# Storing the expert results from ScalarE's own DMA queue instead of GpSimd's

## The chip, the core and the metric

The kernel runs on one core of one Trainium2 chip. A core has TensorE (PE in the profile, with its weight loads as PEld), VectorE (DVE), ScalarE (ACT), GpSimd (POOL) and SyncE (SP), and 16 DMA engines that move data between the chip's memory (HBM) and the on-chip memories. SP, POOL and ACT can issue DMAs. The metric is the time of one execution in microseconds (us). The kernel before takes 3006.18 us, the median of three runs (3002.3 to 3009.66).

## What is computed

One layer of a hybrid decoder over 2048 prompt tokens and 8 x 4 sample tokens (model width 1024): attention and a gated linear recurrence side by side, then a mixture of experts. The change touches the experts alone, which the reference states so:

```python
def expert_block(args):
    toks, e = args
    xb = x_pad[toks]
    hb = jax.nn.silu(xb @ w1[e]) * (xb @ w3[e])
    return hb @ w2[e]
```

Each of 2080 tokens goes to two of 32 experts. `w1` and `w3` are 1024 x 512 per expert, `w2` is 512 x 1024, all float32: 6.29 MB per expert. The two results of a token are weighted by its gates and added, which the kernel does in its last stage.

## The kernel before

A router stage writes every token's row into a table in HBM (`xs_d0`, `xs_d1`, half a row each), sorted by expert. The expert stage then walks 32 experts in a loop written out by expert, with an inner hardware loop over that expert's blocks of 64 rows; the number of blocks is read from `n_blocks` at run time. With this input there are 80 blocks, 1 to 4 per expert. `n` counts blocks over all experts, and every engine keeps its own count. The last stage gathers results from `ys_d` by index.

For block `n` the engines do this, in step by semaphores:

- POOL issues four DMAs of 64 KB that fetch the 64 rows into one of two halves of `x_in` (`load`, L1933 to L1939; the tile is called `rowsP` in the profile), then waits until they have landed, then issues two DMAs of 128 KB that store an earlier result, that of block `n - 2`, from one of two halves of `y` to `ys_d` (`store`, L1941 to L1947).
- ACT turns the landed rows of block `n + 1` into another layout (`landed`, L1963 to L1968; `o_rs` in the profile), and DVE transposes them into `xT` (L2028 to L2030; `o_sq` in the profile).
- PE multiplies `xT` with `w1` and `w3` (`hidden`, L1991 to L1996, 128 matmuls in two halves). ACT takes the sigmoid of each half (`gated`), DVE multiplies and transposes it to `hT` (L2034 to L2039), and PE multiplies with `w2` (`out`, L1998 to L2004, 64 matmuls) into one PSUM bank. Because `out` of the next block needs ACT's next sigmoids, ACT's copy of the bank always comes first.
- ACT copies the bank to `y[n & 1]` (`result`, L1974 to L1977), after a wait for the store that last used this half.
- SP streams the weights of later experts into three slots: `w1` and `w3` (2 MB each, L1909) when `hidden` of the last block three experts ago is done, `w2` (four DMAs of 512 KB, L1918) when its result is in the bank.

Each engine runs its own instructions in order, so a wait on one holds everything behind it on that engine. The semaphore `st` counts stores (16 for each DMA), `in` loads, `cp` copies of landed rows, `y` results in the bank and `ye` results copied. `hold` is a wait and a count that no other step reads. DMAs of POOL go by q0 in the profile (`software_dynamic`), those of SP by q1, those of ACT by q10 (both `hardware_dynamic`).

Before the loop, POOL stores 64 rows of zeros at the start of `ys_d` (L1547 to L1549); behind it, one load of a block that nobody uses and the last two stores.

Of the kernel before, what the change touches and what calls it, by code (L numbers as in the profile page):

```python
# [16 lines left out]
D = 1024  # L17
# [18 lines left out]
G = 64  # L36
STRIPS = 4
Q = P // STRIPS
UNITS = G // Q
XW = UNITS * (D // STRIPS)  # L40
# [27 lines left out]
def ds(start, size):  # L68
    return bass.ds(start, size)
# [27 lines left out]
def in_strips(d, row, u):  # L97

    return d[ds(row + u * Q, Q), :].rearrange("b (s n) -> s b n", n=D // STRIPS)


def hold(eng, sem, value, passed):

    eng.wait_ge(sem, value)
    eng.sem_inc(passed, 1)
# [1317 lines left out]
def router(nc, io, keep, sems, k):  # L1423
# [15 lines left out]
    t1, xT = mid[:, 2 * D:3 * D], mid[:, 3 * D:].rearrange("p (c n) -> p c n", c=KC)  # L1439
# [23 lines left out]
    s = {n: k.sem(f"p6_{n}") for n in (  # L1463
        "wr", "small", "set", "cons",
        "oh", "or", "oT", "fe", "hd", "mm0", "mm1", "ev0", "ev1", "x1", "xs", "xn", "xT", "xe",
        "lg", "lc", "both", "cb", "dst", "gd", "ge")}
# [49 lines left out]
    def gpsimd(pool):  # L1516
        pool.memset(w_r[:, :, NG:8], 0.0).then_inc(s["set"], 1)
        pool.memset(b_r[:, NG:8], -3.0e38).then_inc(s["set"], 1)
        pool.iota(iota_i[:, :], pattern=[[1, NE]], base=0, channel_multiplier=0).then_inc(s["set"], 1)
        pool.memset(heads[:, :], 0.0)  # L1520
        pool.memset(tri[:, :], 1.0)
        pool.memset(onesb[:, :], 1.0)
        pool.memset(lga[:, 0, :], 0.0)
        pool.memset(m8a[:, 0, :], 0.0)
        pool.memset(v8a[:, 0, :], 0.0)
        pool.memset(vfa[:, 0, :], 0.0)
        pool.memset(desta[:, 0, :], 0.0)
        pool.drain()
        for half in range(2):
            pool.memset(heads[64 * half:64 * half + 64, 64 * half:64 * half + 64], 1.0)  # L1530
        pool.drain().then_inc(s["hd"], 1)
        pool.affine_select(out=tri[:, :], in_=tri[:, :], compare_op=ALU.is_gt, fill=0.0, base=0,
                           pattern=[[1, P]], channel_multiplier=-1)
        pool.drain().then_inc(s["set"], 1)

        def scatter(i):
            n = size[i]
            pool.wait_ge(s["xn"], i + 1)
            pool.wait_ge(s["dst"], i + 1)
            for j in range(2):  # L1540
                for half in range(2):
                    pool.indirect_dma_start(out=io[f"xs_d{half}"], out_offset=bass.IndirectOffsetOnAxis(ap=dest_u[0:n, i, j:j + 1], axis=0),
                                            in_=xn[i % 3][0:n, half * 512:half * 512 + 512], in_offset=None).then_inc(s_sc[i % 3], 16)

        for i in range(NTL):
            scatter(i)
        pool.wait_ge(sems["go"], 1)  # L1547
        for u in range(UNITS):
            pool.dma_start(in_strips(io["ys_d"], 0, u), keep["y"][:, 0, 0:D // STRIPS]).then_inc(sems["st"], 16)  # L1549
        for b in range(3):  # L1550
            pool.wait_ge(s_sc[b], 64 * len(range(b, NTL, 3)))

# [279 lines left out]
    def emptied(sp, which):  # L1832
# [11 lines left out]
        else:  # L1844
            for b in range(3):
                sp.wait_ge(s_sc[b], 64 * len(range(b, NTL, 3)))

    return sync, gpsimd, scalar, tensor, vector, emptied


def experts_of(nc, io, keep, sems, k, emptied):
# [10 lines left out]
    xT = keep["o_sq"][:, :, :].rearrange("p c n -> p (c n)").rearrange("p (c u b) -> p c u b", c=KC, u=UNITS)  # L1862
    sg, hid = k.sb("sg7", [P, UNITS, P]), k.sb("hid", [P, UNITS, P])
    hT = k.sb("hT", [P, UNITS, EC, Q])
    y = keep["y"]
    yb, h = keep["banks"][3], [keep["banks"][b] for b in (4, 6)]
    s = {n: k.sem(f"p7_{n}") for n in ("in", "cp", "xT", "h0", "h1", "sg", "hT", "y", "ye", "sp")}
    s["st"] = sems["st"]
    s_w13 = [k.sem(f"p7_w13{i}") for i in range(SLOTS)]
    s_w2 = [k.sem(f"p7_w2{i}") for i in range(SLOTS)]  # L1870
# [2 lines left out]
    def blocks_of(eng, e):  # L1873
        return eng.value_load(keep["n_blocks"][0:1, e:e + 1], min_val=1, max_val=CAP // G - 1)

    def experts(eng, body, before=None):

        count = eng.alloc_register(f"blocks_{eng.engine.name}")
        eng.reg_mov(count, 0)
        for e in range(NE):  # L1880
            blocks = blocks_of(eng, e)
            extra = before(e) if before else None
            with eng.Fori(0, blocks) as b:
                body(eng.snap(count, min_val=0, max_val=MAX_BLOCKS), e, b, extra)
                eng.reg_add(count, count, 1)
        return eng.snap(count, min_val=NE, max_val=MAX_BLOCKS)
# [40 lines left out]
        sp.dma_start(keep["x1_s"], io["x1_d"][SEQ:, :]).then_inc(sems["x1_s"], 16)  # L1927

    def gpsimd(pool):
        pool.nop().then_inc(s["ye"], 2)  # L1930
        pool.nop().then_inc(s["cp"], 2)
        pool.wait_ge(sems["placed"], 1)
        def load(n, row):  # L1933
            hold(pool, s["cp"], n + 1, s["sp"])
            for u in range(UNITS):
                for half in range(2):
                    pool.dma_start(x_in[64 * half:64 * half + 64, ds(n & 1, 1), u * (XW // 2):(u + 1) * (XW // 2)].rearrange("p a n -> p (a n)"),  # L1937
                                   in_strips(io[f"xs_d{half}"], row, u)).then_inc(s["in"], 16)
            hold(pool, s["in"], 64 * n + 64, s["sp"])  # L1939

        def store(n):  # L1941

            hold(pool, s["ye"], n + 1, s["sp"])
            hold(pool, s["st"], 32 * n + 32, s["sp"])
            for u in range(UNITS):
                pool.dma_start(in_strips(io["ys_d"], n * G + G, u),  # L1946
                               y[:, ds(n & 1, 1), u * (XW // 2):(u + 1) * (XW // 2)].rearrange("p a n -> p (a n)")).then_inc(s["st"], 16)  # L1947

        def before(e):
            return pool.value_load(keep["offs"][0:1, e:e + 1], min_val=0, max_val=G)  # L1950

        def body(n, e, b, offs):
            load(n, pool.snap(e * CAP + offs + b * G))
            store(n)

        n = experts(pool, body, before)
        load(n, 0)
        store(n)
        store(n + 1)
        hold(pool, s["st"], 32 * n + 96, s["sp"])  # L1960

    def scalar(act):
        def landed(n):  # L1963

            act.wait_ge(s["in"], 64 * n + 64)
            act.wait_ge(s["xT"], 2 * n + 1)
            act.activation(x_turn[:, :].rearrange("p (u c a) -> p u c a", u=UNITS, c=KC),
                           x_in[:, ds(n & 1, 1), :].rearrange("p z (u a c) -> p (z u) c a", u=UNITS, c=KC), ACT.Copy).then_inc(s["cp"], 1)  # L1968

        def gated(n, u):  # L1970
            act.wait_ge(s[f"h{u}"], n + 1)
            act.activation(sg[:, u, :], h[u][:, 0:P], ACT.Sigmoid).then_inc(s["sg"], 1)  # L1972

        def result(n):  # L1974
            act.wait_ge(s["st"], 32 * n + 64)
            act.wait_ge(s["y"], n + 1)
            act.activation(y[:, ds(n & 1, 1), :].rearrange("p a n -> p (a n)"), yb[:, :], ACT.Copy).then_inc(s["ye"], 1)  # L1977

        def body(n, e, b, extra):
            for u in range(UNITS):  # L1980
                gated(n, u)
            landed(n + 1)
            result(n)

        act.nop().then_inc(s["xT"], 1)
        act.wait_ge(sems["placed"], 1)
        landed(0)
        experts(act, body)

    def tensor(pe):  # L1990
        def hidden(i, u):  # L1991
# [35 lines left out]
    def vector(dve):  # L2027
# [17 lines left out]
        experts(dve, body)  # L2045

    return sync, gpsimd, scalar, tensor, vector


def router_experts_phase(nc, io, keep, sems):  # L2050

    with ExitStack() as stack:
# [3 lines left out]
        sems["st"] = k.sem("p7_st")  # L2056
        route_sync, route_gpsimd, route_scalar, route_tensor, route_vector, emptied = router(nc, io, keep, sems, k)
        expert_sync, expert_gpsimd, expert_scalar, expert_tensor, expert_vector = experts_of(nc, io, keep, sems, k, emptied)
        with nc.Block() as block:

# [229 lines left out]
```

## Time and profile before

| What | Value |
|---|---|
| median of three runs | 3006.18 us |
| the profiled execution | 3003.26 us, its span 3001.8 us |
| PE busy | 2644.7 us (88%) |
| DVE busy | 1380.3 us (46%) |
| ACT busy | 1051.2 us (35%) |
| POOL busy | 647.7 us (22%) |
| mean granted PE clock | 0.949 |
| expert stage | about 1844 to 2906 us of the span |

The span runs from the first to the last instruction of the profiled execution. An engine's busy time does not hold waits, branches and, on SP and ACT, the issue of DMAs. The granted clock is a share of 2.4 GHz: 1.0 is that level and 0.5 is 1.2 GHz. A wait is listed with the engine that waits, the line, and what ended it.

### The profile page before, as it was taken

How to read it: one execution, taken by the hardware profiler on the slowest of the kernel's cores; microseconds unless marked ns; L12 is line 12 of the kernel's file. 1: busy time of each engine (PE TensorE's matmuls, PEld its weight loads, DVE VectorE, ACT ScalarE, POOL GpSimd, SP SyncE). 2: the span in 40 equal slices, each digit the busy share in tenths (PEclk: the TensorE clock that was granted, in tenths of full speed). 3: DMA queues.
4: the chain of work that ended last, by engine and by line, in shares of the span. 5: the costliest groups of instructions: out<-in, count | busy, mean ns of one | idle time of the engine just before them, and what ended most of it. 6: DMA issues, size and time to landing. Idle time of an engine off the chain costs nothing. (4 is left out here: it accounts for less than half of the span.)

```text
span 3001.8 us, 63970 instructions
## 1 busy us (share of the span) xinstructions
PE 2644.7 (88%) x23589; PEld 1370.9 (46%) x23589; DVE 1380.3 (46%) x2816; ACT 1051.2 (35%) x1938; POOL 647.7 (22%) x914
## 2 busy tenths in 40 slices
PE   7999999976898998999999995898888887887878
PEld 3444444433454544545435553454455543444443
DVE  2242424235786887978867773121222221221218
ACT  2222222215686776877721221111111111111114
POOL 0101010101121211112102223332233322333233
PEclk9999999998999999999999997899999998999989
DMA  8020202056677767667653436767966779768637
GB/s 315 14 84 14 84 14 84 28 202 203 215 249 233 261 205 263 218 228 244 234 158 126 138 136 218 249 203 223 291 213 211 214 235 332 234 208 280 207 104 315
DMA packets 296450, 576.79 MB, mean 192 GB/s; under 512 B 79766, under 2 KB 96215, under 8 KB 292236
## 3 DMA queue, kind: packets, MB, share of 16 engines
q1 hardware_dynamic: 194472, 427.99, 42.5%
q0 software_dynamic: 101440, 145.99, 16.0%
q8 instruction: 116, 1.90, 0.3%
q14 instruction: 98, 0.80, 0.1%
q10 hardware_dynamic: 324, 0.10, 0.0%
HBM read 460.86 MB, written 112.29 MB: 191 GB/s over the span
## 5 line engine op out<-in xcount | busy, mean ns | idle before, releaser
L1253 DVE TENSOR_TENSOR_SCAN left<-leave,left 128x512 f32<-128x512 f32 (+3 forms) x320 | 358.6, 1121 | 134.6 <-ACT leave L1135 133.9
L442 PE MATMUL bank<-xnT,w_in 128*128 128x512 f32 x768 | 330.3, 592 | 0.0
L1995 PE MATMUL bank<-w,o_sq 128*32 128x256 f32 x3840 | 238.9, 412 | 86.8 <-DVE o_sq L2030 86.8
L2035 DVE TENSOR_TENSOR sg<-sg,bank 128x128 f32<-128x128 f32 x160 | 46.1, 288 | 583.8 <-ACT sg L1972 583.8
L2002 PE MATMUL bank<-w,hT 128*32 128x256 f32 x5120 | 295.8, 381 | 0.0
L1056 POOL DMA_DIRECT2D w_out<-in_cache_v x256 | 137.4, 537 | 661.8 <-issue 654.0
L1995 PE MATMUL bank<-oT,o_sq 128*32 128x256 f32 x3712 | 221.8, 400 | 48.0 <-DVE o_sq L2030 45.5
L1946 POOL DMA_DIRECT2D ys_d<-y x164 | 115.6, 710 | 658.3 <-issue 653.1
L1972 ACT ACTIVATE sg<-bank 128x128 f32<-128x128 f32 x160 | 44.4, 278 | 567.7 <-PE bank L1995 567.7
L1937 POOL DMA_DIRECT2D rowsP<-xs_d x324 | 214.6, 670 | 87.7 <-issue 83.9
L442 PEld LDWEIGHTS bank<-xnT,w_in 128*128 128x128 f32 x768 | 145.6, 190 | 181.8 <-issue 179.1
L1620 PE MATMUL bank<-w_out,w 128*128 128x512 f32 x512 | 227.7, 597 | 0.8 <-DVE w L1684 0.8
L442 PE MATMUL bank<-w_in,xnT 128*128 128x512 f32 x512 | 220.4, 592 | 0.0
L1995 PEld LDWEIGHTS bank<-w,o_sq 128*32 128x32 f32 x3840 | 129.6, 119 | 193.6 <-DVE o_sq L2030 95.1
L2002 PEld LDWEIGHTS bank<-w,hT 128*32 128x32 f32 x5120 | 157.1, 110 | 124.2 <-DVE hT L2039 26.8
L1304 PE MATMUL tb<-ident,take 128*128 128x128 f32 x1088 | 182.8, 286 | 29.8 <-DVE take L1159 25.8
L1135 ACT ACTIVATE leave<-zb,nbiasP 128x512 f32<-128x512 f32 (+3 forms) x320 | 204.5, 639 | 7.8 <-PE zb L1297 7.8
L1137 ACT ACTIVATE take<-zb,biasP 128x512 f32<-128x512 f32 (+3 forms) x320 | 207.2, 647 | 0.0
L1995 PE MATMUL bank<-w_out,o_sq 128*32 128x256 f32 x2688 | 164.4, 407 | 45.2 <-DVE o_sq L2030 43.8
L1159 DVE TENSOR_TENSOR take<-take,left 128x512 f32<-128x512 f32 (+3 forms) x320 | 194.8, 609 | 15.5 <-DVE left L1253 0.4
L1291 PE MATMUL zb<-w 64*128 64x512 f32 (+3 forms) x640 | 163.3, 588 | 30.4 <-ACT take L1137 19.5
L1995 PEld LDWEIGHTS bank<-oT,o_sq 128*32 128x32 f32 x3712 | 123.4, 115 | 144.0 <-DVE o_sq L2030 52.3
(408 smaller groups left out, 3418.4 us busy)
## 6 DMA issues: line engine op xcount, KB each, us to landing
w_out<-in_cache_v POOLq DMA_DIRECT2D x256, 256.0 KB, 5.0
w_out<-in_cache_k SPq DMA_DIRECT2D x256, 256.0 KB, 4.0
w<-in_w SPq DMA_DIRECT2D x128, 512.0 KB, 15.1
w<-in_w SPq DMA_DIRECT2D x22, 2048.0 KB, 14.7
oT<-in_w SPq DMA_DIRECT2D x22, 2048.0 KB, 17.5
w_out<-in_w SPq DMA_DIRECT2D x20, 2048.0 KB, 17.6
ys_d<-zeros SPq DMA_DIRECT2D x32, 816.0 KB
ys_d<-y POOLq DMA_DIRECT2D x166, 128.0 KB, 6.5
```

The lines of the kernel that those rows point to most:

```text
L442: mm = pe.matmul(ps[:, :], w, m, start=(i == 0), stop=(i == len(parts) - 1))
L1056: pool.dma_start(vp[g % 2][:, j, :], cache["cache_v"][ds(number, 1)].rearrange("a p n -> (a p) n")).then_inc(s_vp[g % 2], 16)
L1135: act.activation(leave[n % 4][:, 0:cols], zb[n % 3][:, 0:cols], ACT.Sigmoid, scale=-SCALE, bias=keep["nbiasP"][:, head:head + 1]).then_inc ...
L1137: act.activation(take[n % 4][:, 0:cols], zb[n % 3][:, 0:cols], ACT.Sigmoid, scale=SCALE, bias=keep["biasP"][:, head:head + 1]).then_inc(s_ ...
L1159: dve.tensor_tensor(take[n % 4][:, 0:cols], take[n % 4][:, 0:cols], left[n % 4][:, 1:cols + 1], ALU.mult).then_inc(s_w, 1)
L1253: dve.tensor_tensor_scan(left[n % 4][:, 0:cols][:, ::-1], leave[n % 4][:, 0:cols][:, ::-1], leave[n % 4][:, 0:cols][:, ::-1], left[n % 4][ ...
L1291: mm = pe.matmul(zb[(n + par) % 3][:, 0:cols], qT[pair % 2][half, t * P:t * P + P], kT[pair % 2][half, c * GRP:c * GRP + cols], start=True ...
L1304: mm = pe.transpose(to[:, j * P:j * P + P], take[n % 4][:, j * P:j * P + P], ident[:, :])
L1620: mm = pe.matmul(pb[half][0:n, :], lhs, w_out[:, half, c, :], start=(c == 0), stop=(c == KC - 1))
L1937: pool.dma_start(x_in[64 * half:64 * half + 64, ds(n & 1, 1), u * (XW // 2):(u + 1) * (XW // 2)].rearrange("p a n -> p (a n)"), in_strips( ...
L1995: mm = pe.matmul(h[u][q * Q:q * Q + Q, 0:2 * P], xT[:, c, u, :], w13[i][:, c, :, q * P:q * P + P], start=(c == 0), stop=(c == KC - 1))
L2002: mm = pe.matmul(yb[q * Q:q * Q + Q, u * (XW // 2):(u + 1) * (XW // 2)], hT[:, u, j, :], w2[i][:, j, q * (XW // 2):(q + 1) * (XW // 2)], s ...
```

## The change

ACT now issues the two stores of block `n` itself, right after its copy of that block. It first waits for its own copy (`ye`), then until the stores of block `n - 1` have landed (`st`). The wait for `st` ahead of the copy is gone. POOL issues loads alone: after the four DMAs of a load it still waits for their landing, and before them for a free half of `x_in`. The rows in `ys_d` are the same as before; the zero rows at its start are stored by ACT as well, and the two stores of `y` in its starting state (all zero, to rows that nobody reads) are gone.

```diff
@@ router, gpsimd
         for i in range(NTL):
             scatter(i)
-        pool.wait_ge(sems["go"], 1)
-        for u in range(UNITS):
-            pool.dma_start(in_strips(io["ys_d"], 0, u), keep["y"][:, 0, 0:D // STRIPS]).then_inc(sems["st"], 16)
@@ experts_of, gpsimd
-        pool.nop().then_inc(s["ye"], 2)
         pool.nop().then_inc(s["cp"], 2)
...
-        def store(n):
-
-            hold(pool, s["ye"], n + 1, s["sp"])
-            hold(pool, s["st"], 32 * n + 32, s["sp"])
-            for u in range(UNITS):
-                pool.dma_start(in_strips(io["ys_d"], n * G + G, u),
-                               y[:, ds(n & 1, 1), u * (XW // 2):(u + 1) * (XW // 2)].rearrange("p a n -> p (a n)")).then_inc(s["st"], 16)
...
         def body(n, e, b, offs):
             load(n, pool.snap(e * CAP + offs + b * G))
-            store(n)
 
         n = experts(pool, body, before)
         load(n, 0)
-        store(n)
-        store(n + 1)
-        hold(pool, s["st"], 32 * n + 96, s["sp"])
@@ experts_of, scalar
         def result(n):
-            act.wait_ge(s["st"], 32 * n + 64)
             act.wait_ge(s["y"], n + 1)
             act.activation(y[:, ds(n & 1, 1), :].rearrange("p a n -> p (a n)"), yb[:, :], ACT.Copy).then_inc(s["ye"], 1)
+            hold(act, s["ye"], n + 1, s["sa"])
+            hold(act, s["st"], 32 * n + 32, s["sa"])
+            for u in range(UNITS):
+                act.dma_start(in_strips(io["ys_d"], n * G + 3 * G, u),
+                              y[:, ds(n & 1, 1), u * (XW // 2):(u + 1) * (XW // 2)].rearrange("p a n -> p (a n)")).then_inc(s["st"], 16)
...
         act.nop().then_inc(s["xT"], 1)
+        act.wait_ge(sems["go"], 1)
+        for u in range(UNITS):
+            act.dma_start(in_strips(io["ys_d"], 0, u), y[:, 0, 0:D // STRIPS]).then_inc(s["st"], 16)
         act.wait_ge(sems["placed"], 1)
         landed(0)
-        experts(act, body)
+        act.wait_ge(s["st"], 32)
+        n = experts(act, body)
+        hold(act, s["st"], 32 * n + 32, s["sa"])
```

On POOL, in the loop over blocks, this stands before the change from the last DMA of a load to the end of the block (`p7_in` is `in`, `p7_ye` is `ye`, and `p1_sqs` is the number that `st` has here):

```order
L1937 DMA rowsP<-xs_d 64x1x256
L104 ISA
L104 ISA [waits p7_in,p7_ye]
L1946 ISA [waits p1_sqs]
L1946 DMA ys_d<-y 4x32x256
L1946 ISA
L1946 DMA ys_d<-y 4x32x256
L1885 ISA
L1883 COMPARE_AND_BRANCH
```

And this is there with the change, up to the reads for the next expert:

```order
L1933 DMA rowsP<-xs_d 64x1x256
L104 ISA
L1882 ISA [waits p7_in]
L1880 COMPARE_AND_BRANCH
L1871 TENSOR_LOAD n_blocks
L1871 ISA x2
L1938 TENSOR_LOAD offs
```

The waits for `ye` and `st` and both stores are gone from POOL; the wait for the load's own landing has stayed.

On ACT, in the same loop, this stands before the change from the copy of the landed rows to the end of the block (`p7_y` is `y`):

```order
L1967 ACTIVATE o_rs<-rowsP 128x512
L1975 ISA
L1977 REGISTER_ALU [waits p7_y,p1_sqs]
L1977 ISA
L1977 ACTIVATE y<-bank_3 128x512
L1885 ISA
L1883 COMPARE_AND_BRANCH
```

And this with the change:

```order
L1951 ACTIVATE o_rs<-rowsP 128x512
L1960 REGISTER_ALU [waits p7_y]
L1960 ISA
L1960 ACTIVATE y<-bank_3 128x512
L104 ISA [waits p7_ye]
L1964 ISA [waits p1_sqs]
L1964 DMA ys_d<-y 4x32x256
L1964 ISA
L1964 DMA ys_d<-y 4x32x256
L1882 ISA
L1880 COMPARE_AND_BRANCH
```

The wait for `st` moved from ahead of the copy to behind it, and the two DMAs stand between the copy and the next block's sigmoids.

## Rows read from the trace of the kernel before

**Rows 1.** Expert stage: us, PE, PEld, DVE, ACT, POOL busy, clock, DMA share, GB/s

```profile
1844.00:2906.00 1062.00, 900.45 (x15360) 500.24 (x15360) 222.16 (x642) 185.17 (x324) 325.99 (x482) 0.93 0.76 233
```

**Rows 2.** Timeline of PE: two blocks with a wait ahead, one without

```profile
2090.70 9.67 PE L1995 MATMUL bank<-w,o_sq 128*32 128x256 f32 x128 [5.26 <-DVE o_sq L2030]
2100.20 3.69 PE L2002 MATMUL bank<-w,hT 128*32 128x256 f32 x64
2103.83 7.11 PE L1995 MATMUL bank<-oT,o_sq 128*32 128x256 f32 x128
...
2117.58 7.11 PE L1995 MATMUL bank<-oT,o_sq 128*32 128x256 f32 x128 [3.13 <-DVE o_sq L2030]
```

**Rows 3.** Waits from 1820 to 2925 us: total us, times, longest

```profile
ACT o_rs L1967 <- DMA rowsP<-xs_d: 227.0, 51, 9.1
...
PE bank L1995 <- DVE o_sq L2030: 176.1, 41, 19.8
...
ACT y L1977 <- DMA ys_d<-y: 36.3, 17, 2.2
...
PEld bank L2002 <- DVE hT L2039: 26.8, 80, 0.4
```

**Rows 4.** Timeline of POOL: start, us, line, operation, idle before and its releaser

```profile
2102.58 2.65 POOL L1937 DMA_DIRECT2D rowsP<-xs_d  x4 [0.55 <-ACT o_rs L1967]
2116.73 1.42 POOL L1946 DMA_DIRECT2D ys_d<-y  x2 [11.51 <-issue]
2119.85 2.65 POOL L1937 DMA_DIRECT2D rowsP<-xs_d  x4 [1.71 <-issue]
```

**Rows 5.** Timeline of ACT and of DVE in the block without a wait

```profile
2104.18 0.60 ACT L1977 ACTIVATE y<-bank 128x512 f32 x1 [2.21 <-DMA ys_d<-y]
2107.55 0.28 ACT L1972 ACTIVATE sg<-bank 128x128 f32<-128x128 f32 x1 [2.77 <-PE bank L1995]
...
2115.93 1.12 ACT L1967 ACTIVATE o_rs<-rowsP 128x512 f32 x1 [4.65 <-DMA rowsP<-xs_d]
...
2108.59 0.42 DVE L2039 STREAM_TRANSPOSE hT<-hid 128x128 f32<-128x128 f32 x1
```

**Rows 6.** All DMA from 2104.9 to 2105.7 us, one packet not weights

```profile
DMA packets 144, 0.29 MB, mean 366 GB/s; under 512 B 1, under 2 KB 1, under 8 KB 144
```

**Rows 7.** DMA queues from 2107.5 to 2113 us: packets, MB, share of 16 engines

```profile
q1 hardware_dynamic: 571, 1.14, 82.2%
q0 software_dynamic: 545, 0.33, 27.2%
```

**Rows 8.** DMA issues from 1840 to 2909 us: count, KB each, median us to landing

```profile
rowsP<-xs_d POOLq DMA_DIRECT2D x320, 64.0 KB, 6.1
```

**Rows 9.** Timeline of ACT, then of SP: DMA issues

```profile
1.05 0.40 ACTq L179 DMA_DIRECT2D vec_rows<-in_b_ada  x1
...
1.05 0.36 SPq L144 DMA_DIRECT2D c_rows<-in_c_prompt  x1
...
2104.02 6.49 SPq L1918 DMA_DIRECT2D w<-in_w  x4
```

**Rows 10.** DMA queues from 2908.5 to 2915 us: two stores, nothing beside

```profile
DMA packets 288, 0.27 MB, mean 41 GB/s; under 512 B 224, under 2 KB 224, under 8 KB 288
...
ys_d<-y POOLq DMA_DIRECT2D x2, 128.0 KB, 3.9
```

**Rows 11.** DMA queues, 0 to 16 us; issues, KB each, us to landing

```profile
q10 hardware_dynamic: 324, 0.10, 3.7%
...
w_gate<-in_rg_wa POOLq DMA_DIRECT2D x2, 64.0 KB, 6.9
...
biasP<-in_sb_bias ACTq DMA_DIRECT2D x1, 4.0 KB, 10.0
```

**Rows 12.** Busy time by stretch, as in Rows 1: the end of that store

```profile
2912.90:2913.60 0.70, 0.00 (x0) 0.00 (x0) 0.00 (x0) 0.00 (x0) 0.00 (x0) 0.50 0.24 99
```

**Rows 13.** DMA queue q0 from 2099 to 2117 us: two stores, one load

```profile
q0 software_dynamic: 864, 0.53, 14.8%
```

More of the change, by code:

```diff
@@ L1866, in experts_of @@
     yb, h = keep["banks"][3], [keep["banks"][b] for b in (4, 6)]
-    s = {n: k.sem(f"p7_{n}") for n in ("in", "cp", "xT", "h0", "h1", "sg", "hT", "y", "ye", "sp")}
+    s = {n: k.sem(f"p7_{n}") for n in ("in", "cp", "xT", "h0", "h1", "sg", "hT", "y", "ye", "sp", "sa")}
     s["st"] = sems["st"]
```

## The prediction

> **What bounds the kernel now.** I read the busy times first, then the waits of the expert stage, then the timelines of POOL, PE and ACT there, and the DMA queues last. The expert stage takes 1062 us for 80 blocks, so 13.28 us a block, and PE is busy in 900.45 of them [rows 1]. A block that waits for nothing takes 10.6 us: its `hidden` starts at 2103.83, and its `out` ends at 2114.45, where the next wait of 3.13 us begins [rows 2]. What PE waits for is DVE's transposed rows, 176.1 us in 41 waits, and behind that ACT waits for the landing of POOL's loads, 227.0 us in 51 [rows 3]. After such a wait `hidden` can take 9.67 us instead of 7.11, since PE comes back at a lower clock; the mean granted clock in the stage is 0.93 [rows 1, 2]. Weights are never late: no wait of PE for SP's DMAs is in the list. So loads set the pace.
>
> The timeline of POOL shows why. Load 20 is issued at 2102.58 and has landed when ACT moves on at 2115.93, 13.3 us later. Only then does POOL issue the stores (2116.73), and the next load follows at 2119.85 [rows 4, 5]. One load is in flight at a time, and 3.9 us pass between a landing and the next issue.
>
> Why a load takes 13.3 us is a matter of the DMA engines. With weights alone, 144 packets pass in 0.8 us on 16 engines, 0.089 us each, 366 GB/s [rows 6]. With POOL's queue beside them, 571 weight packets take 5.5 us, 0.154 us each, and 545 packets of POOL pass in that time [rows 7]. So the queues take turns, packet by packet, and one inserted packet costs the weights (0.154 - 0.089) x 571 / 545 = 0.068 us, though it has only 0.6 KB on average.
>
> **The change, part by part.**
>
> POOL loses the stores. That takes away the 1.42 us of issue and most of the waiting around it, so the next load can start about 1 to 1.7 us after a landing (the gap before its issue is 1.71 us at a new expert) instead of 3.9 [rows 4]. The load still waits for its own landing. With both halves of `x_in` in use as before, POOL can now run a whole block ahead of PE. By this alone a load cycle beside weights is 13.3 + 1 = 14.3 us, less what the missing store packets give back, and about 6 + 1 outside (one DMA of a load lands in 6.1 us in the median [rows 8]). At best PE never waits: 80 x (13.28 - 10.6) = 214 us less. That is the end of the scale below.
>
> ACT loses its wait ahead of the copy, 36.3 us in 17 [rows 3]; it comes back as the wait behind the copy, with sigmoids queued behind it.
>
> ACT gains two issues for each block. The trace has DMA issues by ACT at the start of the kernel alone, twelve of them, beside issues by SP; the first takes 0.40 us [rows 9]. At that price two issues, the wait for its own copy and some register work make about 1.4 us. ACT's copy ends at 2104.78; the next sigmoid is at 2107.55 and `hT` follows 1.46 us after it (2109.01), while `out` needs it at 2110.94, when `hidden` ends [rows 2, 5]. So ACT may be busy or waiting for 4.7 us after the copy before PE loses anything, and 3.3 us are left beyond the issues. PE's work hides the issues; a wait for the previous store is hidden as long as that store lands within 10.6 + 3.3 = 13.9 us of its issue.
>
> How long a store takes on ACT's queue is the disputed price; no large DMA of ACT is in this trace. A lower bound is POOL's, 3.9 us with nothing beside it [rows 10]. Beside other traffic the nearest row is ACT's own: 4 KB took 10.0 us to land while POOL's transfers of 64 KB took 6.9 [rows 11]. Now the packets. POOL's two stores are 288 packets: 224 small ones and 64 of 4 KB, so four pieces of 1 KB go in one packet [rows 10]. On ACT's queue pieces are not joined: its twelve DMAs at the start move 224 separate rows (64 of 512 bytes, 32 of 2 KB, 128 of 32 bytes), and their 324 packets are those 224 and 100 that tell of landings [rows 11]. A store on ACT's queue is then 256 packets of 1 KB. At its end a store of POOL keeps 0.24 of the engines busy, that is 4 of 16, one for each strip of `ys_d` [rows 12]. If ACT's two stores use the same four, each of these gets 64 packets a block; if they spread over all, 16. I take the four: two instructions of one shape give a fixed split nothing by which to choose differently. The other end stays in the range.
>
> By the Trainium skill (DMA: Bandwidth & Descriptors, section on why a DMA increments its semaphore by 16), a DMA uses as many engines as divide the outermost sizes of both sides, up to 16, and those issued by SP and ACT take the lowest-numbered ones, POOL's the next ones in turn. That would be the same four for both stores; the share of 0.24 agrees for POOL, and no run here shows it for ACT.
>
> The sum, for an engine of those four and one expert (2.5 blocks). Weights: 6.29 MB at 366 GB/s, 17.2 us. A load is 864 - 288 = 576 packets, 36 on each engine; a store of POOL is 18 [rows 10, 13]. Now: 17.2 + 2.5 x 54 x 0.068 = 26.4 us of the 33.2 us that 2.5 blocks take, 0.79; the profile's share is 0.76 [rows 1], so the measure holds. Changed: 17.2 + 2.5 x (36 + 64) x 0.068 = 34.2 us, 13.7 us a block with those four never idle: 80 x (13.7 - 13.28) = 34 us more. They can't be quite without idle time, but packets that meet no weights cost less than 0.068; I take 40 us more. A store beside weights then lands in 64 x 0.157 = 10 us for its turns and at least 3.9 for the rest, 14 us, just past the 13.9 that ACT can hide, so ACT's wait is where the time shows. PE no longer waits for rows but for `hT`.
>
> The start and the end: zero rows move from POOL to ACT, beside the router's last work, and cost nothing there; the last store loses one landing of its predecessor, 2 us or so, which I leave out.
>
> The profiled execution took 3003.26 us, 2.9 under the median of the runs shown. 3003.3 + 40 + 2.9 gives 3046 us.
>
> **The rivals.**
>
> *The four engines hold* (my forecast, 3046). For it: 1 KB pieces, the 0.24, and 10.0 us for 4 KB. Against it: 0.068 is an average beside weights, and weights are in flight only part of the time. Its own range: with the four engines in use for 96% of the time it is 14.3 us a block, 80 more, and 35 for clock lost in new waits, 3120; with inserted packets at 0.05 and 90% use, (17.2 + 12.5) / 0.9 = 33.0 us an expert, it is 13.2 a block, 6 less, 3000.
>
> *Stores land in time* (faster). The place is ACT's wait behind the copy, the price is what loads cost now, and it decides below 13.9 us of landing: stores spread over 16 engines, or get through faster. Then an engine needs 17.2 + 2.5 x 52 x 0.068 = 26.0 us an expert and loads are the bound: 13.3 us less a quarter of its packets (14 of 54 at 0.154 is 2.2) and 1.2 of gap make 12.3 us a load beside weights, so 2.1 loads in 26.0 us and 0.4 at 7.2: 28.8 us, 11.5 a block; 80 x 1.76 is 141 less, and with some waits left about 110: 2896.
>
> *The issue blocks* (slower, more than the forecast). At 2104.02, when a result is in the bank, SP issues four weight DMAs for 6.49 us [rows 9], just as ACT wants to issue. If ACT had to wait for all of them it would be ready at 2111.3, 1.8 us too late, at 31 experts: 56 us on top, 3102. Against it: at 1.05 us ACT and SP issue side by side in 0.40 and 0.36 us [rows 9].
>
> By the Trainium skill (Perfetto Trace Analysis, section DMA Instruction, HWDGE), a sequencer locks the descriptor generator for its own use while it issues. The rows at 1.05 us do not bear that out; no row shows ACT issuing while SP's issue is held up.
>
> **How the numbers follow.** Four engines 0.60, stores in time 0.33, blocked issue 0.07. About 0.3%, 9 us, is what a measurement of this kernel can tell from no change. The forecast's case is slower in 0.50, the same in 0.08, faster in 0.02; the second is faster in 0.32 and the same in 0.01; the third is slower. Slower 0.57, same 0.09, faster 0.34. The range reaches from a little below the second case, 2885, to the end of the first, 3120.
>
> **What would show it.** Right: PE's wait for DVE's `o_sq` falls from 176 us to under 60 while waits for `hT` (26.8 us now, at the weight loads [rows 3]) grow past 150; ACT waits over 200 us between its copy and its stores; landings of `ys_d` have a median over 9 us and a longest over 16; weights take longer to land than now. The share of all DMA engines should fall while the stage gets no shorter. The second case shows in `ys_d` landings under 9 us, an expert stage under 970 us and waits for `hT` as they are now. ACT issues of several us would show the third. The forecast is wrong in its core if `ys_d` packets on ACT's queue are not 256 of 1 KB a block.

## The result and the profile after

The changed kernel takes 2988.09 us (median of 6 runs) where the kernel before, also run six times, took 3007.61 beside it: a ratio of 0.9938, 95% interval 0.9924 to 0.9953, so about 19 us faster. Of the kernel before's six runs one took 10748 us; it counts in the 3007.61 and not in the ratio. The forecast was 3046, slower. The profiled execution has a span of 2982.5 us.

First the expert stage (us, busy time of PE, PEld, DVE, ACT and POOL, clock, DMA share, GB/s), then the waits from 1820 to 2915 us (total, times, longest), both of the kernel after.

```profile
1849.00:2889.00 1040.00, 887.69 (x15360) 501.16 (x15360) 212.88 (x642) 183.29 (x324) 210.00 (x320) 0.94 0.77 237
```

```profile
ACT sg L1956 <- DMA ys_d<-y: 233.0, 29, 12.5
...
PEld bank L1995 <- DVE hT L2032: 172.0, 81, 8.4
PE bank L1995 <- DVE hT L2032: 139.0, 37, 7.9
POOL rowsP L1933 <- ACT o_rs L1951: 132.8, 14, 14.0
ACT sg L1956 <- issue: 90.6, 12, 11.1
...
PE bank L1988 <- DVE o_sq L2023: 31.7, 5, 19.6
ACT o_rs L1951 <- DMA rowsP<-xs_d: 28.1, 7, 8.5
```

The stage is 22 us shorter than in [rows 1]. PE's wait for rows is nearly gone, 31.7 us where it was 176.1 [rows 3], and 19.6 of that is the first block. But `hT`, which kept PE's weight loads waiting 26.8 us in all before, now keeps them waiting 172.0 and the matmuls 139.0 (none before). Together PE's matmuls wait 170.7 us: one wait was traded for another. POOL is ahead for once (it waits 132.8 us for a free half of `x_in`), and ACT is late: its sigmoids stand behind the landing of a store (the row that ends in "issue" is the same wait where the profile names no releaser). Of the 22 us, 12.8 are PE's own busy time, 887.69 from 900.45, at a slightly higher clock.

The timelines of ACT and PE after show how (start, us, idle before and its releaser).

```profile
2471.51 1.36 ACTq L1964 DMA_DIRECT2D ys_d<-y  x2
2474.14 0.45 ACT L1956 ACTIVATE sg<-bank 128x128 f32<-128x128 f32 x2 [10.25 <-DMA ys_d<-y]
2474.53 1.13 ACT L1951 ACTIVATE o_rs<-rowsP 128x512 f32 x1
2481.20 0.60 ACT L1960 ACTIVATE y<-bank 128x512 f32 x1 [5.54 <-PE bank L1995]
2486.99 1.87 ACTq L1964 DMA_DIRECT2D ys_d<-y  x2
2490.14 0.45 ACT L1956 ACTIVATE sg<-bank 128x128 f32<-128x128 f32 x2 [8.34 <-DMA ys_d<-y]
```

```profile
2475.64 5.32 PE L1995 MATMUL bank<-w,hT 128*32 128x256 f32 x64 [5.67 <-DVE hT L2032]
2480.79 7.08 PE L1988 MATMUL bank<-oT,o_sq 128*32 128x256 f32 x128
2491.64 5.35 PE L1995 MATMUL bank<-w,hT 128*32 128x256 f32 x64 [3.77 <-DVE hT L2032]
...
2505.77 3.66 PE L1995 MATMUL bank<-w,hT 128*32 128x256 f32 x64 [1.88 <-DVE hT L2032]
```

The store issued at 2471.51 has landed when ACT issues the next, at 2486.99, 15.5 us later. Both sigmoids of the next block could have run by 2487.87, when `hidden` ends (2480.79 + 7.08); they run only behind the two stores, one straight after the other (2490.14, x2), and PE has waited 3.77 us for `hT` by 2491.64. The `out` behind a long wait takes 5.3 us in place of 3.66, at a granted clock of 0.67 (2475.64 to 2480.79) in place of 1.00 (2505.77 to 2509.25).

The issue itself is cheap. ACT's instruction group of the stores (duration in ns, min/median/max), and who waited for the line:

```profile
L1964 ACTq DMA_DIRECT2D ys_d<-y x160: 576/582/1122, 1863.7 to 2890.3; - x160
...
  ACT sg L1956: 323.6, 41
```

The DMA queues after, from 1840 to 2895 us (packets, MB, share of 16 engines; last line: count, KB each, us to landing):

```profile
q1 hardware_dynamic: 84480, 203.57, 58.9%
q0 software_dynamic: 46656, 21.84, 10.3%
q10 hardware_dynamic: 21384, 21.24, 6.4%
...
rowsP<-xs_d POOLq DMA_DIRECT2D x324, 64.0 KB, 6.8
```

ACT's queue alone from 2889 to 2900 us, where only the last store is on it:

```profile
q10 hardware_dynamic: 264, 0.26, 8.0%
```

The busy times (columns as in the stage's row above) of 2 us in that store:

```profile
2891.00:2893.00 2.00, 0.00 (x0) 0.00 (x0) 0.00 (x0) 0.00 (x0) 0.00 (x0) 0.77 0.26 72
```

A store is 256 packets of 1 KB and 8 that tell of landings, and while the last one runs, with no other work beside it, 0.26 of the engines are busy, four of 16. The profile has no landing times for ACT's stores, but the trace has the events of the semaphore `st`. For the store issued at 1879.86 us, in order of time, four to each of the pair's DMAs:

```
first DMA   11.29 11.34 11.48 11.81 us after the issue
second DMA  14.69 14.82 15.11 15.47
```

About 1.0 us after each issue there is one early event, and then these four: four engines. Over all 80 stores the last event comes 5.0 us (shortest), 7.0 (lower quarter), 12.8 (median), 15.3 (upper quarter), 19.8 (longest) after the issue. By the Trainium skill (DMA: Bandwidth & Descriptors, section on why a DMA increments its semaphore by 16) the issuing sequencer adds at once what is missing to 16, and then only the engines that a DMA of ACT uses report, as many as divide the outermost sizes of both sides; these are 4 and 32, and the trace agrees: one early event, then four.

### The profile page after: what moved, and what is told of

Its sections match the earlier page's. It is cut to its first block and busy times, and to the rows that moved or that the text cites. A ratio compares the mean times of both kernels' runs of the same rounds, so it can differ in the third digit from the quotient of the medians.

```text
span 2982.5 us, 63788 instructions
## 1 busy us (share of the span) xinstructions
PE 2632.6 (88%) x23589; PEld 1370.2 (46%) x23589; DVE 1371.9 (46%) x2816; ACT 1049.2 (35%) x1938; POOL 528.1 (18%) x748
## 5 line engine op out<-in xcount | busy, mean ns | idle before, releaser
L1995 PE MATMUL bank<-w,hT 128*32 128x256 f32 x5120 | 332.3, 416 | 139.1 <-DVE hT L2032 139.0
L1995 PEld LDWEIGHTS bank<-w,hT 128*32 128x32 f32 x5120 | 170.1, 119 | 293.9 <-DVE hT L2032 172.0
L1988 PE MATMUL bank<-w,o_sq 128*32 128x256 f32 x3840 | 219.6, 388 | 27.4 <-DVE o_sq L2023 27.4
L1988 PE MATMUL bank<-oT,o_sq 128*32 128x256 f32 x3712 | 205.6, 379 | 0.0
L1159 DVE TENSOR_TENSOR take<-take,left 128x512 f32<-128x512 f32 (+3 forms) x320 | 194.7, 609 | 15.5 <-DVE left L1253 0.4
L1304 PEld LDWEIGHTS tb<-ident,take 128*128 128x128 f32 x1088 | 119.9, 142 | 148.1 <-issue 80.9
L1339 PE MATMUL tb<-ident,w_out 128*128 128x128 f32 x1024 | 159.6, 279 | 30.7 <-DMA w_out<-in_cache_k 21.7
L1067 ACT ACTIVATE wT<-tb 128x512 f32<-128x512 f32 (+3 forms) x240 | 131.9, 550 | 123.7 <-PE tb L1304 122.9
## 6 DMA issues: line engine op xcount, KB each, us to landing
w<-in_w SPq DMA_DIRECT2D x128, 512.0 KB, 13.8
w<-in_w SPq DMA_DIRECT2D x22, 2048.0 KB, 17.5
oT<-in_w SPq DMA_DIRECT2D x22, 2048.0 KB, 17.5
```

The costliest lines, as they stand in the source:

```text
L1159: dve.tensor_tensor(take[n % 4][:, 0:cols], take[n % 4][:, 0:cols], left[n % 4][:, 1:cols + 1], ALU.mult).then_inc(s_w, 1)
L1304: mm = pe.transpose(to[:, j * P:j * P + P], take[n % 4][:, j * P:j * P + P], ident[:, :])
L1339: mm = pe.transpose(to[:, i * P:i * P + P], kp[g % 2][:, i, f * P:f * P + P], ident[:, :])
L1988: mm = pe.matmul(h[u][q * Q:q * Q + Q, 0:2 * P], xT[:, c, u, :], w13[i][:, c, :, q * P:q * P + P], start=(c == 0), stop=(c == KC - 1))
L1995: mm = pe.matmul(yb[q * Q:q * Q + Q, u * (XW // 2):(u + 1) * (XW // 2)], hT[:, u, j, :], w2[i][:, j, q * (XW // 2):(q + 1) * (XW // 2)], s ...
```

## The experiments

Theory A says that four full DMA engines set the time, theory B the place of ACT's wait, and theory C, first on record ahead of e11, that one store is under way at a time. All ratios are to the kernel before as measured beside the run (2999 to 3006 us); the changed kernel's is 0.9938. The edits are shown shortened: semaphore counts that follow from them are left out, and so are words of the access patterns. "Rows" and "hT" are PE's two waits in the profiled execution, in us; "block" is the expert stage of that execution, from the first `hidden` to the last `out`, over 80. A dash means that PE had no such wait. Landings of ACT's stores are read from the trace's events of `st`, as above. e4, e5 and e6 leave out all or half of the results.

| Run | us | ratio (95%) | rows | hT | block |
|---|---|---|---|---|---|
| before | 3006.18 | 1 | 176.1 | - | 13.26 |
| after | 2988.09 | 0.9938 (0.9924-0.9953) | 31.7 | 139.0 | 12.99 |
| e1 stores cut by strip | 2914.69 | 0.9720 (0.9699-0.9740) | 119.4 | - | 12.19 |
| e2 store one block later | 2969.56 | 0.9891 (0.9859-0.9923) | 84.8 | 66.0 | 12.79 |
| e3 before, stores ahead of the landing wait | 2932.97 | 0.9779 (0.9763-0.9795) | 122.1 | - | 12.36 |
| e4 no stores | 2909.85 | 0.9697 (0.9677-0.9717) | 122.4 | - | 12.20 |
| e5 half the bytes | 2933.25 | 0.9777 (0.9761-0.9792) | 41.2 | 91.9 | 12.41 |
| e6 half the packets | 2917.52 | 0.9722 (0.9708-0.9736) | 127.6 | 0.5 | 12.36 |
| e7 stores and loads cut | 2787.05 | 0.9287 (0.9273-0.9301) | 17.9 | - | 10.63 |
| e8 after, loads cut | 2957.16 | 0.9843 (0.9826-0.9859) | 17.9 | 131.3 | 12.72 |
| e9 before, loads cut | 2875.91 | 0.9573 (0.9558-0.9588) | 92.3 | - | 11.62 |
| e10 before, both cut | 2890.93 | 0.9627 (0.9612-0.9643) | 97.6 | - | 11.82 |
| e11 two stores under way | 2960.06 | 0.9855 (0.9832-0.9878) | 136.9 | 12.4 | 12.58 |
| e12 e3, loads cut | 2793.89 | 0.9306 (0.9283-0.9329) | 18.1 | - | 10.67 |

**e1: the same store on more engines.**

```diff
-for u in range(UNITS):
-    act.dma_start(in_strips(io["ys_d"], n * G + 3 * G, u), y[:, n & 1, half u])
+for q in range(STRIPS):
+    act.dma_start(io["ys_d"][64 rows, strip q] as "b u n", y[q * Q:q * Q + Q, n & 1, :] as "p u n")
```

> The changed kernel, but each block's store is cut by strip (four DMAs, both outer sizes 32) and no longer by half of the block (two DMAs, outer sizes 4 and 32); the 256 packets of 1 KB stay, ACT issues two DMAs more (1.2 us). Theory A, four engines carry the stores and are the limit: spread over 16 engines a store beside weights lands in under 10 us instead of 15.5, PE's waits for hT fall from 139 us to under 50, about 90 us less than the changed kernel, 2900 us. Theory B, one store in flight at a time with the sigmoids queued behind its landing, whichever engines carry it: landings stay near 15 us, and the time within 10 us of the changed kernel, 2980 to 3000. If the number of packets in all engines is what counts, the weights land later too: 2990 or more.

The waits in it, from 1820 to 2915 us:

```profile
ACT o_rs L1951 <- DMA rowsP<-xs_d: 161.8, 39, 10.1
...
PE bank L1988 <- DVE o_sq L2023: 119.4, 35, 19.9
...
ACT sg L1956 <- DMA ys_d<-y: 56.3, 14, 5.5
```

Theory A's side came in, and theory B's did not: no wait of PE for `hT`, 2914.69 against 2900 expected. Each DMA now has 16 landing events, and a store lands in 11.6 us at most (median 8.7, upper quarter 9.6). Theory C says the same of this edit, so e1 doesn't tell A from C. That is 2.2% below the changed kernel, from an edit that issues more. Four engines in place of 16 had cost (0.9938 - 0.9720) x 3000, some 65 us.

**e4: the floor.** Both holds and the two issues behind ACT's copy are taken out.

> The changed kernel without the stores of results (that part is left out: 256 packets a block, ACT's two issues and both its waits). The floor for any way of storing. Theories A and B both say that loads alone never hold PE up: 80 blocks of 10.43 us, 834 us, and a few waits at the start, instead of 1039: 2790 to 2830 us. If loads beside weights are still late (12 us each, two in three blocks beside weights), 2860 to 2900.

2909.85: the low figure was wrong, and the second, 2860 to 2900, is missed by 10 us. Without any store PE still waits 122.4 us for rows, since loads remain late (ACT waits 166.4 us in 38 for their landing). e1 is within 0.3% of this, their intervals overlap, so a store on 16 engines costs next to nothing here.

**e2: the wait in another place.**

```diff
             landed(n + 1)
+            store(n)     # the holds and DMAs of block n - 1
             result(n)
```

> The changed kernel, but ACT waits for the previous store and issues a block's store one block later, behind the next block's sigmoids and the move of its loaded rows, ahead of its copy. Same queue, same 256 packets on the same engines. Theory A, the four engines are full and the limit: the wait only moves, stores still take their 15 us each beside weights; 2970 to 2990. Theory B, the place of the wait is the cost: sigmoids no longer queue behind it, some 7 us of wait instead of 3.3 are hidden; waits for hT fall from 139 us to under 60, 60 us less than the changed kernel, about 2930.

2969.56, in runs from 2948 to 2983: at the lower end of theory A's 2970 to 2990 and far from theory B's 2930. PE's wait for `hT` fell to 66.0, where B said under 60, but the one for rows rose to 84.8. The wait only changes its place; ACT's copy now stands behind it, 386.0 us in 54 (`ACT y L1960 <- DMA ys_d<-y`), and landings are as long as before (median 12.9 us). So the place of the wait is a small part of its cost.

**e5 and e6: half the bytes, half the packets.**

```diff
 e5: in_strips(io["ys_d"], n * G + 3 * G, u)[:, :, 0:XW // 4], y[:, n & 1, first half of half u]
 e6: for u in range(1):
```

> The changed kernel, but each stored piece is 512 bytes and not 1 KB (the second half of each piece is left out): as many packets on as many engines, half the bytes. If what a store pays beside weights is its turns (64 packets on each of four engines at 0.157 us, whatever they hold), landings stay at 15 us there and the time is the changed kernel's within 12 us, 2970 to 2990. If it is bytes on four engines, landings beside weights fall to about 11 us, under the 13.9 that ACT can hide, and the time comes near the kernel with spread stores: 2915 to 2935.

> The changed kernel, but only the first of a block's two stores is issued (half of the results is left out): 32 packets of 1 KB on each of four engines and not 64, one issue less. By turns of 0.157 us a store beside weights lands in 32 x 0.157 + 5 = 10 us, inside the 13.9 that ACT can hide, so the time falls at once to that of the kernel with spread stores, 2910 to 2925: what a store costs past that point is what counts, not its packets. If each packet on the four engines costs the same, wherever it lands, the gain is half the way from the changed kernel (2983) to the one without stores (2910): 2945.

The waits of e5 from 1820 to 2915 us:

```profile
ACT sg L1956 <- issue: 140.0, 20, 11.6
...
ACT sg L1956 <- DMA ys_d<-y: 121.8, 17, 10.3
PE bank L1995 <- DVE hT L2032: 91.9, 34, 7.0
```

In e5 the long landings did nearly what turns say (upper quarter 14.3 us, from 15.3; the median fell further, from 12.8 to 10.4), while the time, 2933.25, was at the figure for bytes: ACT's wait fell only from 323.6 to 261.8 us, yet 48 us went. Neither expectation had the link from landing to time right; it is taken up below. e6 met its first figure, 2917.52: no store takes longer than 13.3 us, and PE's wait for `hT` is 0.5 us, so the gain isn't in proportion to packets.

**e3: the loads' part alone.**

```diff
 # POOL, kernel before
             load(n, pool.snap(e * CAP + offs + b * G))   # now without its wait for the landing
             store(n)
+            in_place(n)                                  # hold for the landing
```

> The kernel before, with one thing changed: POOL waits for its load's landing behind the two stores, not ahead of them, so that stores are issued while the load is under way and the next load follows a landing at once. Stores stay on POOL's queue with four pieces in a packet. If the gap between a landing and the next load (3.9 us) was what the kernel before lost: loads beside weights come every 14 to 15 us instead of 17, PE's wait for rows falls from 176 us to under 110; 2930 us, less than the changed kernel. If the store's packets, now beside the load's, cost the load as much as the gap: 2990 to 3010.

2932.97, as in the first case, though PE's wait for rows is 122.1 and not under 110: issuing POOL's loads sooner is worth 67 us by itself, with the stores left on POOL's queue. The changed kernel had freed the loads too, and lies 48 us above e3.

**e7, e8, e9: the loads cut by strip,** with stores cut on ACT (e7), stores of the changed kernel (e8), and the kernel before (e9).

```diff
-    for half in range(2):
-        pool.dma_start(x_in[64 * half:64 * half + 64, n & 1, half u], in_strips(io[f"xs_d{half}"], row, u))
+for q in range(STRIPS):
+    pool.dma_start(x_in[q * Q:q * Q + Q, n & 1, :] as "p u n", io[f"xs_d{q // 2}"][64 rows, strip q] as "b u n")
```

> Stores cut by strip as in the first experiment, and POOL's loads cut the same way (four DMAs with outer sizes 32 and 32, before four with 2 and 32), the same bytes. PE then still waits 119 us for rows, as without any stores. If a load, too, is late beside weights since few engines carry each of its DMAs, it lands in some 8 us instead of 12, waits for rows fall under 50, 2840 us. If its time beside weights is the start of a DMA and not its packets, nothing changes, 2905 to 2925; if pieces are no longer joined in this cut, loads are longer, 2930 or more.

> The changed kernel with its stores as they are (two DMAs a block on ACT's queue, four engines), but POOL's loads cut by strip: that takes 448 packets of 16 bytes out of each load and leaves 128. If the landing of a store beside weights is set by its own 64 turns with the weights on those four engines, it stays at 15 us, ACT still waits in about 40 blocks, and only the remaining waits for rows go: 2930 to 2970. If the loads' small packets made the store late, it lands under 14 us, ACT hides it, and the time falls to 2790 to 2830.

> The kernel before, stores on POOL's queue behind each load's landing, with the loads alone cut by strip. In the experiment with both cut a load lands in 9 us where it took 12. If the length of a load is all that held the kernel before, POOL's cycle beside weights is 9 + 4 = 13 us in place of 17 and 10 outside, under PE's 10.4 on average: 2800 to 2840. If the stores between loads still cost their place, 2870 to 2920, and moving them is worth 80 us or more.

POOL's queue and the landing of its loads, from 1840 to 2800 us in e1 and to 2680 in e7 (packets, MB, share; count, KB, us), then e7's expert stage:

```profile
q0 software_dynamic: 45510, 21.31, 10.7%
...
rowsP<-xs_d POOLq DMA_DIRECT2D x318, 64.0 KB, 7.0
```

```profile
q0 software_dynamic: 10314, 21.12, 8.1%
...
rowsP<-xs_d POOLq DMA_DIRECT2D x321, 64.0 KB, 5.7
```

```profile
1843.00:2694.00 851.00, 839.30 (x15360) 491.94 (x15360) 222.19 (x642) 190.49 (x324) 170.74 (x320) 0.99 0.84 289
```

e7 is the best of all, 2787.05: PE is busy 839.30 of 851.00 us, at clock 0.99, and a block takes 10.63. e8 shows that short loads help little where the store holds the pace, 28 us: its wait for rows is down to the first block's 17.9, but the one for `hT` stays at 131.3 and the upper quarter of store landings at 15.1 us. So it isn't the loads' packets that make the store late; and with short loads the four engines cost 167 us (0.9843 against e7's 0.9287), not 65. e9 is at its second figure: with short loads, stores between them on POOL cost some 86 us against e7 (0.9573 against 0.9287). The new cut of the loads takes away packets and may change the engines too; no run separates the two.

**e10 and e12: without ACT's queue.** e10 is e9 with POOL's stores cut by strip as well; e12 is e3 with loads cut.

> As the last, with POOL's stores cut by strip as well (four DMAs a block in place of two, all on POOL). If a cut store lands sooner and has no small packets, the load's cycle is shorter still: 2790 to 2820. If two more issues on POOL (0.7 us each) and their place ahead of the next load count for more: 2830 or above, slower than with loads alone cut.

> Stores on POOL's queue as in the kernel before, issued between a load's issue and its landing (third experiment), and the loads cut by strip. If ACT's queue isn't needed once loads are short and no longer wait for stores: a load's cycle is 9 us of landing beside weights and 1 of issue, under 10.4, so 2790 to 2815, level with the best so far (2787). If the stores' issues and waits on POOL still delay the next load: 2830 or above.

e10 is slower than e9 (0.9627 against 0.9573, intervals apart), although a store's DMA lands sooner (4.9 us in the median, from 6.8): this fits the second case, two more issues on POOL ahead of the next load, which wasn't tested by itself. e12 reaches e7's time, the intervals overlap. ACT's queue wasn't needed for it.

**e11: two stores under way.**

```diff
+hold(act, s[f"q{z}"], 32 * (stores so far on z) + 1)   # z = n & 1, ahead of the copy
 act.activation(y[:, z, :], yb[:, :], ACT.Copy)
-hold(act, s["st"], 32 * n + 32, s["sa"])
-act.dma_start(...).then_inc(s["st"], 16)
+act.dma_start(...).then_inc(s[f"q{z}"], 16)
```

> The changed kernel, stores as they are (two DMAs a block, 256 packets on four engines), but two blocks' stores may be under way at once: each half of y has its own semaphore, and ACT waits ahead of a copy for the store of two blocks before, no longer behind the copy for that of one. Theory C, a block takes the larger of 10.43 us and the landing of the store before it, since one store is under way at a time (in the changed kernel the mean of that larger number is 12.97 us and a block takes 12.99): with two under way the wait goes, and 64 turns of 0.157 us, 10 us, fit into a block; the time is that of the kernel with spread stores, 2910 to 2935. Theory A, the four engines are full at 34.2 us an expert: no gain, 2975 to 2990.

The waits of PE in e11 from 1866 us on, and ACT and PE at the start of the stage:

```profile
PE bank L2025 <- DVE o_sq L2060: 117.2, 36, 10.2
...
PEld bank L2032 <- DVE hT L2069: 26.6, 79, 0.3
```

```profile
1862.05 1.28 ACT L1956 ACT_TABLE_LOAD   x1 [18.99 <-issue]
...
1864.84 5.03 PE L2032 MATMUL bank<-w,hT 128*32 128x256 f32 x64 [12.39 <-DVE hT L2069]
```

This is the one run that theory C forecast, and its mechanism holds: behind the first block PE never waits for `hT` (26.6 us of weight loads, as in [rows 3]), although stores land no sooner than in the changed kernel (median 13.7 us, upper quarter 15.4). 41 of the 80 are still under way when the next is issued. The time, 2960.06, missed both figures. Part of that is the edit's own, since ACT's loop had to be rewritten to walk pairs of blocks: ACT first reads 32 block counts (18.99 us, and PE waits 12.39 for it), and reloads its table 39 times in the stage. In the profiled execution, the fastest of the five (2945.28), the stage is 31 us longer than in e1, of which that wait is 12.4 and longer waits for rows 17.5 (136.9 against 119.4). Why rows come later, and what the other runs lose beside that, stays open.

## Why the prediction was wrong

The mechanism was found and its sum was not. 2988 lies below the forecast case's own range, 3000 to 3120; that the whole range holds it is luck, owed to an end drawn for stores that land in time, which they did not. Point by point:

*Right.* PE's wait for rows fell below 60 (31.7). ACT waits over 200 us between copy and stores (323.6 in 41). Landings have a median over 9 and a longest over 16 (12.8 and 19.8), and beside weights 15 us stand where 14 were said. 256 packets of 1 KB a store, on four engines. The wait moved to `hT`: at the weight loads, the row that was named, it is 172.0, past 150. The issue is 0.58 us and not 0.40, and PE's work hides it. No issue was blocked by SP (the longest took 1.12 us). The rival for stores that land in time, 2896, was within 1% of what e1 showed once the store was cut.

*Not borne out.* Weights of 512 KB land in 13.8 us, 1.4 sooner than before, those of 2 MB up to 1.9 later. The share of the engines rose from 0.76 to 0.77, and the stage got shorter.

*The step that failed* is "Changed: 17.2 + 2.5 x (36 + 64) x 0.068 = 34.2 us, 13.7 us a block with those four never idle", with 40 us taken for it. An expert in fact took 1038.8 / 32 = 32.5 us, and in e11, with the same packets on the same engines, 1006.3 / 32 = 31.4: 34.2 is no floor. The price of an inserted packet was too high, one price for packets of 16 bytes, 1 KB and 4 KB. In the profile after, q10's packets took 0.064 x 16 x 1055 / 21384 = 0.051 us each, and those of q0 0.103 x 16 x 1055 / 46656 = 0.037, since eight in nine of them are short; by its share in [rows 7], q0's took 0.272 x 16 x 5.5 / 545 = 0.044. With weights at their share of 0.589 (19.1 us of 32.5) an estimate for the four engines is 19.1 + 2.5 x (36 x 0.037 + 64 x 0.051) = 30.6 us, 12.2 a block. As a floor that is 980 us for the stage, 81 below the one before; the forecast had 34 above. So the four engines, nearly full, did not decide the sign. The check "0.79; the profile's share is 0.76" could not show this: it is an average with a POOL store's packets spread over all 16 engines, 18 on each, and has no 1 KB packet in it.

*What set the time instead* is a chain that the prediction had priced with the wrong rule. It let a landing of up to 13.9 us pass as hidden, 10.6 for the block and 3.3 of slack. But a store isn't issued before the last has landed, so slack used in one block is missing in the next, and a late store moves every later one. The trace after shows it block by block: 44 of the 80 landings are longer than 10.43 us, and behind each of these the next store is issued 0.24 to 0.26 us after the landing. Put each block at the larger of 10.43 us (a block of PE without waits, the median from one end of `out` to the next) and the landing of its store: the mean of that number is 12.97 us after, and a block takes 12.99; in e5 it is 12.38 against 12.41, in e8 12.72 against 12.72. In e1 (10.48) and e6 (10.80) stores are no longer the longer side, and loads set the block (12.19, 12.36). With 3.3 us hidden in every block, as the rule of 13.9 has it, after would be 11.3. e11 takes the chain away, and the wait for `hT` goes with it; e2 leaves one store under way, gives it more slack, and wins 0.2 us a block (the rule gives 13.04 there, so it is an upper bound where the wait has more slack).

*Why faster in spite of that:* the loads. Before, a block took 13.26 us because of POOL's cycle, in which the next load was issued only behind two stores; e3 shows 67 us for issuing loads at once. The forecast worked out a load's new cycle but had the engines' sum override it. What the loads gave (3000 to 2915, e1) and what the four engines took back (2915 to 0.9938 x 3000 = 2981) leaves the 19 us.

## What to carry to other kernels

Where a buffer's next transfer waits for the last one's landing, set a block at the larger of its work and that landing, block by block: slack counts once, not each time (12.97 us so reckoned, 12.99 measured). Before moving a transfer to another queue, look at how many engines its outermost sizes give it; cutting the same bytes by 32 partitions, instead of by 4 strips in stores and 2 in loads, did more (e7, 6.5% below the changed kernel) than moving the stores to another queue (0.6%). And an occupancy of DMA engines is a floor only if the price of each packet is read for that kind of packet.

## What the runs showed of the hardware

- A load cut by two strips is 576 packets on POOL's queue, 448 of them of 16 bytes; cut by 32 partitions, the same 256 KB are 128 packets (64 of 4 KB), and a DMA of it lands in 5.7 us in the median (e7) in place of 7.0 (e1).
- ACT's stores aren't joined: 256 packets of 1 KB, where POOL's hold 4 KB each.
- A DMA of stores on ACT's queue has four landing events at outermost sizes of 4 and 32 (after), and 16 at 32 and 32 (e1); the upper quarter of landings of a block's results is 15.3 us against 9.6.
- Half the bytes in as many packets (e5) took the upper quarter of store landings from 15.3 us to 14.3 only, and the median from 12.8 to 10.4; half the packets (e6) took them to 11.1 and 9.6.
- In e11, 41 of 80 stores on ACT's queue were under way when the next was issued, on the same four engines, and they landed about as fast as one at a time (median 13.7 us against 12.8).
